# A hybrid decoder trunk on eight cores: half of the mixers' output turned by a DMA through DRAM, and several loads, waits and slots moved

### What does this kernel compute?

```python
def _mixer(h, ...):
    qa, ka, va, hq, hf, hi, hg = jnp.split(h @ w_in, offs, axis=-1)
    ...
    oa = _rms_norm(sliding_window_attention(qa, ka, va, sinks), attn_norm_g)     # 512 wide
    oh, S = _hgrn2(fq, kin, vin, logf, S0)
    oh = _rms_norm(oh, hgrn_norm_g) * jax.nn.silu(hg)                            # 512 wide
    y = jnp.concatenate([oa, oh], axis=-1).astype(h.dtype) @ w_out
    return y, S, nk, nv

def _decoder_layer(x, ...):
    x = _layer_norm(ALPHA * x + 0.5 * _swiglu(x, ffn1_w13, ffn1_w2), ln1_g, ln1_b)
    y, S, nk, nv = _mixer(x, ...)
    x = _layer_norm(ALPHA * x + y, ln2_g, ln2_b)
    x = _layer_norm(ALPHA * x + 0.5 * _swiglu(x, ffn2_w13, ffn2_w2), ln3_g, ln3_b)
```

### Which lines change?

Blocks of units 1 to 8: `oan` is stored by SyncE to a new DRAM buffer `mxd` in slot 9 + 4m and loaded back turned (`dma_start_transpose`) into `mixT[:, 0:4, :]` in slot 10 + 4m, after the previous block's `out_mm`; TensorE's four transposes of `oan` are left out there, ScalarE's copy takes 512 columns in place of 1024, and `out_mm` waits for it only ahead of the fifth matmul. Unit 0 keeps the path by TensorE, with `mix_tr` in slot 20 (was 18) and `out_mm` in slot 23 (was 21), and the steps behind it moved along. ScalarE's `gates(0)` in unit 0 writes small buffers of their own (`eps`) and waits for no store. Loads are moved: two loads of the sample's value cache (`CV`) from ahead of unit 0 into its slots 6 and 8, two of the key cache one block earlier in the last pass, four turned loads of `xbf` from unit 0 into unit 1, and four loads of `Wbig` in unit 2 from slots 1, 3, 5, 7 to 3, 6, 9, 12. The last rows' final step and store are done in two halves of 512 columns, in this order.

```diff
@@ -142,6 +142,7 @@
     x2b = scr("x2b", [NT, D])
+    mxd = scr("mxd", [NT, 512])
     st = ExitStack()
@@ -250,6 +251,7 @@
     ept = [at_off(f"ept{i}", XOFF + 20480 + 8192 + i * 2048, [128, 512], F32) for i in range(2)]
+    eps = [at_off(f"eps{i}", XOFF + 20480 + 8192 + 12288 + i * 512, [128, 128], F32) for i in range(2)]
     ps = [st.enter_context(nc.psum_tensor(f"ps{i}", [128, 512], F32)) for i in range(8)]
@@ -273,6 +275,8 @@
     d_cx = sig("d_cx", 16)
+    d_mxa = sig("d_mxa", 16)
+    d_mta = sig("d_mta", 16)
     d_xt = sig("d_xt", 16)
@@ -667,21 +671,25 @@
             bank(TB, a_t, ("mt", u, m))
-            e.wait_ge(v_m.h, v_m[u, "oan", m])
-            for c in range(4):
-                e.transpose(psb[TB][:, c * 128:(c + 1) * 128], oan[m % 2][:, c * 128:(c + 1) * 128], identb[:])
+            if u == 0:
+                e.wait_ge(v_m.h, v_m[u, "oan", m])
+                for c in range(4):
+                    e.transpose(psb[TB][:, c * 128:(c + 1) * 128], oan[m % 2][:, c * 128:(c + 1) * 128], identb[:])
             e.wait_ge(v_m.h, v_m[u, "orb", m])
...
         def out_mm(u, m):
-            e.wait_ge(a_t.h, a_t["mt", u, m])
+            if u:
+                e.wait_ge(d_mta.h, d_mta[u, m])
             if u == 0:
...
                 for kc in range(8):
+                    if h == 0 and kc == (4 if u else 0):
+                        e.wait_ge(a_t.h, a_t["mt", u, m])
                     i = e.matmul(P[:], lhsT=mixT[:, kc, :], rhs=Wout[:, kc * 1024 + h * 512:kc * 1024 + (h + 1) * 512], start=(kc == 0), stop=(kc == 7))
@@ -774,9 +782,9 @@
                 i.then_inc(p_m.h, p_m.t((0, "o", 0)))
-            if s == 18:
+            if s == 20:
                 mix_tr(0, 0)
-            if s == 21:
+            if s == 23:
                 out_mm(0, 0)
@@ -885,11 +893,11 @@
                     e.wait_ge(v_m.h, v_m[u, "qd", c - 2])
-                elif c == 0:
+                elif c == 0 and u:
                     pk = ROWI[u, "M", 0][3]
...
                     e.wait_ge(d_sb[0].h, d_sb[0][pk])
-                x_ = ept[c % 2]
+                x_ = (ept if u else eps)[c % 2]
                 per = 8 if u == 0 else 64
@@ -976,6 +984,9 @@
             e.wait_ge(v_m.h, v_m[u, "oa", m])
+            if u > 1 or m > 1:
+                pu, pm = (u, m - 2) if m > 1 else (u - 1, m + 2)
+                e.wait_ge(d_mxa.h, d_mxa[pu, pm])
             e.activation(out=oan[m % 2][:], in_=E[0][:], func=AF.Square, accum_out=ssa[:, 0:1]).then_inc(a_m.h, a_m.t((u, "sa", m)))
@@ -1000,7 +1011,8 @@
                 e.wait_ge(p_d.h, p_d[pu, "wo", pm, 1])
-                ev_x(key, mixT[:])
+                e.wait_ge(p_t.h, p_t[key])
+                e.copy(out=mixT[:, 4:8, :], in_=psb[TB][:, 512:1024].rearrange("p (k t) -> p k t", k=4)).then_inc(a_t.h, a_t.t(key))
             w = who(u, s, 7)
@@ -1057,7 +1069,7 @@
                 square_o(0, 0)
-            if s == 19:
+            if s == 21:
                 ev_x(("mt", 0, 0), mixT[:])
@@ -1358,18 +1370,18 @@
             w = who(u, s, 13)
-            if u == 0 and s == 22:
+            if u == 0 and s == 24:
                 w = (0, 0)
...
             w = who(u, s, 14)
-            if u == 0 and s == 23:
+            if u == 0 and s == 24:
                 w = (0, 0)
...
             w = who(u, s, 15)
-            if u == 0 and s == 24:
+            if u == 1 and s == 0:
                 w = (0, 0)
@@ -1423,7 +1435,14 @@
                 ln_a(("T", m), lna, d_lna, None)
-                ln_b(("T", m), lna)
+                if m < 4:
+                    ln_b(("T", m), lna)
+            e.wait_ge(v_r.h, v_r[("T", 4), "A"])
+            e.wait_ge(g_r.h, g_r["T", 4])
+            for h in range(2):
+                hs = slice(h * 512, (h + 1) * 512)
+                e.scalar_tensor_tensor(out=row[0][:, hs], in0=row[0][:, hs], scalar=stat[:, 0, 3:4], in1=lna[:, 1024 + h * 512:1536 + h * 512], op0=ALU.mult,
+                                       op1=ALU.add).then_inc(v_r.h, v_r.t((("T", 4), "B", h)))
 
@@ -1558,8 +1577,8 @@
                 row_store_b(e, (i, m))
-                if i == 4 and m in (2, 3):
-                    q = m - 2
+                if i == 4 and m in (1, 2):
+                    q = m - 1
                     e.dma_start(out=ckb[q][:], in_=ck_in[8 * q:8 * q + 8].rearrange("b w f -> w b f")).then_inc(d_ck[q].h, d_ck[q].t(0))
@@ -1595,11 +1614,6 @@
         e.wait_ge(g_m.h, g_m["cv1"])
-        for g in range(2):
-            if g:
-                e.wait_ge(d_cvl.h, d_cvl[0])
-            e.dma_start(out=CV[:, :, g, 0:64], in_=cv_in[:, :, g * 64:(g + 1) * 64].rearrange("b w f -> w b f")).then_inc(d_cvl.h, d_cvl.t(g))
-        e.wait_ge(p_d.h, p_d[0, "f", 0])
         LOADS = {11: ("M", 0), 15: ("M", 1), 16: ("F", 0), 18: ("F", 1), 19: ("M", 2), 20: ("F", 2), 22: ("F", 3), 23: ("M", 3)}
@@ -1617,6 +1631,12 @@
                         row_load(e, (u,) + L)
+                if u == 0 and s in (6, 8):
+                    g = s // 2 - 3
+                    e.wait_ge(p_d.h, p_d[0, "g", 2 + 3 * g])
+                    if g:
+                        e.wait_ge(d_cvl.h, d_cvl[0])
+                    e.dma_start(out=CV[:, :, g, 0:64], in_=cv_in[:, :, g * 64:(g + 1) * 64].rearrange("b w f -> w b f")).then_inc(d_cvl.h, d_cvl.t(g))
                 if u == 0:
@@ -1635,13 +1655,13 @@
                     row_store_b(e, (u - 1, "M", 3))
-                if u == 1 and s == 0:
+                if u == 1 and s == 1:
                     row_store_b(e, (0, "M", 0))
...
                 w = who(u, s, 14)
-                if u == 0 and s == 23:
+                if u == 0 and s == 24:
                     w = (0, 0)
@@ -1762,11 +1782,31 @@
 
+        def mix_store(u, m):
+            r0 = urow(u, "M", m)
+            e.wait_ge(v_m.h, v_m[u, "oan", m])
+            e.dma_start(out=mxd[r0:r0 + 128, :], in_=oan[m % 2][:]).then_inc(d_mxa.h, d_mxa.t((u, m)))
+
+        def mix_turn(u, m):
+            r0 = urow(u, "M", m)
+            pu, pm = (u, m - 1) if m else ((u - 1, 3) if u > 1 else (0, 0))
+            e.wait_ge(d_mxa.h, d_mxa[u, m])
+            e.wait_ge(p_d.h, p_d[pu, "wo", pm, 1])
+            e.dma_start_transpose(out=mixT[:, 0:4, :], in_=mxd[r0:r0 + 128, :]).then_inc(d_mta.h, d_mta.t((u, m)))
+
         for u in range(NU + 1):
             for s in range(NS if u < NU else 5):
-                for n in RL.get((u, s), ()):
-                    if u or s > 1:
-                        ring_load(n)
+                loads = [n for n in RL.get((u, s), ()) if u or s > 1]
+                for n in loads[:1]:
+                    ring_load(n)
+                w = who(u, s, 10)
+                if w:
+                    mix_turn(*w)
+                for n in loads[1:]:
+                    ring_load(n)
+                w = who(u, s, 9)
+                if w:
+                    mix_store(*w)
                 if 18 <= s <= 21:
@@ -1783,8 +1823,8 @@
                     x2_tr(*w)
-                if u == 0 and 6 <= s <= 9:
-                    m = s - 6
+                if u == 1 and s < 4:
+                    m = s
                     if m == 0:
@@ -1796,9 +1836,9 @@
                         e.dma_start(out=dst_[:, 0:120, :], in_=src_[:, 8:128, :]).then_inc(d_cc[w_].h, d_cc[w_].t(0))
-                if u == 2 and s in (1, 3, 5, 7):
-                    q = s // 2
-                    if s == 1:
+                if u == 2 and s in (3, 6, 9, 12):
+                    q = s // 3 - 1
+                    if q == 0:
                         e.wait_ge(p_d.h, p_d[1, "d", 3, 1])
@@ -1854,8 +1894,12 @@
                     ring_load(n)
-        for m in range(5):
+        for m in range(4):
             row_store(e, ("T", m))
+        for h in range(2):
+            e.wait_ge(v_r.h, v_r[("T", 4), "B", h])
+            e.dma_start(out=ROWI["T", 4][2][:, h * 512:(h + 1) * 512], in_=row[0][:, h * 512:(h + 1) * 512]).then_inc(
+                d_st[0].h, d_st[0].t(("T", 4) if h else ("T", 4, "a")))
         last = {}
...
             last[b] = key
```

### What does the profiler show before the change?

One profiled execution on the slowest core, in us unless ns is written; L12 is line 12 of the kernel. 1 busy time (PEld: TensorE's weight loads), 2 busy tenths in 40 slices (PEclk: granted clock), 3 DMA queues, 4 the chain that ended last, 5 costly groups with the idle time before them and its releaser, 6 DMA issues.

```text
span 2529.3 us, 42915 instructions; the slowest of 8 cores (2517.6 to 2529.3 us)
## 1 busy us (share of the span) xinstructions
PE 2461.4 (97%) x14704; PEld 1315.9 (52%) x14704; DVE 1191.0 (47%) x2083; ACT 771.8 (31%) x1285; POOL 401.1 (16%) x581
## 2 busy tenths in 40 slices
PE   7999999999997999999999999999999999999997
PEld 4757576665753444444444444444444444444573
DVE  1242423324243554664564664654744754745624
ACT  2112121111214224334344244244154253253120
POOL 1020101102021120220210311301301301202201
PEclk9999999999998999999999999999999999999999
DMA  9969955666688974576555654664565566464531
GB/s 169 178 149 150 215 84 81 112 76 136 81 196 201 269 196 158 153 210 223 154 169 181 167 172 139 167 181 148 139 195 170 135 181 165 131 186 140 171 101 59
DMA packets 197615, 397.72 MB, mean 157 GB/s; under 512 B 90960, under 2 KB 109520, under 8 KB 195152
## 3 DMA queue, kind: packets, MB, share of 16 engines
q1 hardware_dynamic: 162320, 290.42, 38.8%
q0 software_dynamic: 35088, 104.58, 24.1%
HBM read 340.77 MB, written 111.41 MB: 179 GB/s over the span
## 4 chain that ended last, share of the span: by engine, by line
PE 93%; DMA 3%; SPq 1%; issue 1%; ACT 1%; DVE 1%; POOL 0%; POOLq 0%; DVEq 0%; another core or an unknown queue 0%; ACTq 0%
PE ps L463 24%; PE ps L467 24%; PE ps L478 24%; PE ps L531 7%; PE ps L685 5%; PE ps L542 4%; PE ps L616 1%; PE ps L492 1%; DMA row<-wout 1%; PE ps L629 1%; PE ps L550 1%; SPq L1818 1%; DMA xs<-xin 1%; DMA W13R<-w13a 0%; PE ps L452 0%
## 5 line engine op out<-in xcount | busy, mean ns | idle before, releaser
L463 PE MATMUL ps<-Xu,ring 128*128 128x512 bf16 x1584 | 377.5, 381 | 21.9 <-DMA ring<-scr_w13a 8.2
L467 PE MATMUL ps<-Xu,ring 128*128 128x512 bf16 x1584 | 375.0, 380 | 0.0
L478 PE MATMUL ps<-Wbig,hT 128*128 128x512 bf16 x1584 | 353.9, 381 | 0.0
L1144 DVE TENSOR_TENSOR hT<-tg,ps 128x512 bf16<-128x512 f32 x198 | 136.0, 687 | 325.9 <-PE ps L467 287.6
L463 PE MATMUL ps<-Xp,W13R 128*128 128x320 bf16 x1760 | 277.0, 301 | 5.5 <-DMA W13R<-w13a 4.1
L1144 DVE TENSOR_TENSOR hTp<-silp,ps 128x320 bf16<-128x320 f32 x220 | 106.9, 487 | 360.7 <-PE ps L467 360.7
L467 PE MATMUL ps<-Xp,W13R 128*128 128x320 bf16 x1760 | 276.2, 300 | 0.0
L478 PE MATMUL ps<-Wbig,hTp 128*128 128x512 bf16 x1232 | 269.8, 379 | 0.0
L467 PEld LDWEIGHTS ps<-Xu,ring 128*128 128x128 bf16 x1584 | 155.2, 98 | 188.0 <-issue 2.0
L463 PEld LDWEIGHTS ps<-Xu,ring 128*128 128x128 bf16 x1584 | 149.4, 98 | 194.6 <-issue 31.6
L478 PEld LDWEIGHTS ps<-Wbig,hT 128*128 128x128 bf16 x1584 | 152.3, 98 | 175.5 <-issue 2.7
(11 more groups left out here) (175 smaller groups left out, 2444.8 us busy)
## 6 DMA issues: line engine op xcount, KB each, us to landing
ring<-scr_w13b SPq DMA_DIRECT2D x176, 512.0 KB, 3.7
ring<-scr_win SPq DMA_DIRECT2D x92, 512.0 KB, 5.2
ring<-scr_w13a SPq DMA_DIRECT2D x44, 512.0 KB, 4.9
x1d<-row SPq DMA_DIRECT2D x33, 512.0 KB, 4.3
row<-x1d POOLq DMA_DIRECT2D x33, 512.0 KB, 4.7
x2d<-row SPq DMA_DIRECT2D x33, 512.0 KB, 6.1
row<-x2d POOLq DMA_DIRECT2D x33, 512.0 KB, 5.6
y<-row SPq DMA_DIRECT2D x33, 512.0 KB, 5.5
```

The source lines that it names most:

```text
L463: i = e.matmul(P[:, 0:hi - lo], lhsT=W[:, o + kc * 256:o + kc * 256 + 128], rhs=X[:, kc, lo:hi], start=(kc == 0), stop=(kc == 7))
L467: i = e.matmul(P[:, 0:hi - lo], lhsT=W[:, o + kc * 256 + 128:o + kc * 256 + 256], rhs=X[:, kc, lo:hi], start=(kc == 0), stop=(kc == 7))
L478: i = e.matmul(P[:], lhsT=H[:, j, m * 128:(m + 1) * 128], rhs=Wbig[:, j * 1024 + h * 512:j * 1024 + (h + 1) * 512], start=(j == 0), stop=( ...
L1144: e.tensor_tensor(out=dst, in0=bufs[SILB[kg]][:, 0:N], in1=ps[BANK[ku]][:, 0:N], op=ALU.mult).then_inc(v_d.h, v_d.t(ku))
```

### What were the times without the change?

| what | value |
|---|---|
| timed runs, median (lowest to highest) | 2682.57 us (2555.39 to 2707.86) |
| the profiled execution's own time | 2530.88 us |
| its span, slowest core | 2529.3 us |
| spans of the eight cores | 2517.6 to 2529.3 us |
| mean granted TensorE clock, by core | 0.991 to 0.994 |
| TensorE busy | 2461.4 us, 97% |
| VectorE, ScalarE, GpSimd busy | 1191.0, 771.8, 401.1 us |
| DMA moved | 397.72 MB, mean 157 GB/s |

### What happened to the run time?

Run time went down by 0.63%.

| | before | changed |
|---|---|---|
| time, median | 2533.87 us | 2516.99 us |
| ratio, 95% interval | | 0.9937 (0.9923 to 0.9950) |
| the profiled execution's span, slowest core | 2529.3 us | 2511.7 us |
| span, mean of the eight cores | 2522.9 us | 2507.1 us |
| granted TensorE clock, by core | 0.991 to 0.994 | 0.993 to 0.996 |

The kernel is 16 us shorter (0.0063 × 2533.87; 13 to 20 us by the interval), half of the forecast 32. (Six cores for the busy time, as the records of cores 2 and 4 lack some 200 matmuls. The times are medians of 15 runs of each kernel; the 2682.57 us shown earlier was the median of three. All ratios in this document leave out the runs in which a die ran slower at a lower granted clock.) The two parts of the fall, 10.4 us busy and 6.2 us of waits, make 16.6 us, beside the 15.8 us by which the mean span fell.

The account below looks back on a forecast made before the run. TensorE was taken to bound the kernel; 12.6 us of transposes, 18 of waits and 1 at the end made about 32 us, and 2555 less 32 gave about 2520 us, 8 times in 10 between 2490 and 2665.

Parts of the forecast that it names:

- TensorE bounds the kernel, so only its own work and its gaps count: Whole kernel: TensorE busy 2461.4 of 2529.3 us, with the chain of waits on it for 93%.
- Each transpose priced at 98 ns, 12.6 us for 128: Attention half: 132 transposes cost TensorE 13.0 us busy; taking away 128 removes 12.6 us from the path.
- Half to all of five single waits to go, 18 us of 24.1: TensorE's waits at moved loads or slots: qT, KT (8.4 us together) and orb go, two ring-piece waits halve; about 18 us.
- 1 us at the end: End of the kernel: the halved last step and store may bring 1 us.
- Extra DMA traffic on SyncE's queue harmless, against a rival that had TensorE starve 3 us per block: 32 stores, 32 turned loads: short delays hidden; rival: 96 us over 32 blocks, about 2590 us (slower by over 2%: 0.06).
- The forecast time of 2520 us: Whole kernel's timed run: 2555 us, the lower of the earlier timed runs, less 32, about 2520 us.

### Why the direction was right and the sum twice the gain

The change made the kernel 16 us shorter (ratio 0.9937, 0.9923 to 0.9950): TensorE lost transposes worth 7.0 us, its waits fell by 6.2 us (7.1 less in unit 0, 0.9 more elsewhere), and 3.0 us of slow matmuls behind the waits went with them, 16.2 us together. The forecast had 12.6 us for the transposes, 18 for the waits and 1 for the end, 32 in all. The largest miss is the waits: those for `qT` and for the first ring piece of the feed-forward in unit 0 were taken one by one, although what is saved at the first is waited at the second, behind SyncE's queue. The second is the price of a transpose, 98 ns forecast and 55 ns measured.

**TensorE bounds the kernel, so only its own work and its gaps count: held.** The mean span fell by 15.8 us; TensorE's busy time fell by 10.4 and its waits by 6.2. ScalarE's busy time fell by 14.0 us, and the sum needs none of it.

**Each transpose priced at 98 ns, 12.6 us for 128: failed.** The number was read off the group's busy time. In a group of four short matmuls that time includes the tail of the last one, during which the next matmuls already run. The chain of waits gives 0.22 us for four. With the transposes done five times over the kernel took 28.6 us longer for 512 more, 56 ns each; with the new route alone on the old kernel it was 5 us shorter (2.5 to 7.3), not 12.6, and TensorE's waits in all had not grown to explain the gap (49.2 us after 50.7). The Trainium skill, "TensorE: Matmul & The Clock Gate", section "Step-by-step: what each phase is for", says the same of the drain: a matmul's drain overlaps the next one's fill, and the gap between matmuls is N cycles. The trace agrees, with 55 ns for 128 columns. The Trainium skill's section "Back-to-back issue gap" on the same page puts a stream of short matmuls with weight loads at about 81 ns each, which would be an estimated 41 us for the 512; the measured 28.6 us decides against it here.

**Half to all of five single waits to go, 18 us of 24.1: failed.** The five are TensorE's waits for the first ring piece of the feed-forward in unit 0 (`scr_w13a`), for `qT`, `orb` and `KT`, and for a ring piece of `scr_win` in unit 2. As means of the eight cores they were 18.5 us and are 11.1, 7.3 less; all waits together fell by 6.2, as that for the turned rows of `x2b` grew by 1.0. One went as forecast: orb's (3.8 us on average), by two slots of delay, and with it the slow matmuls behind it. KT's 2.9 us stayed to the tenth. It is not the gate that KT waits for: ScalarE copies it behind `log_f(0)`, ahead of which ScalarE is idle for 2.6 us in both kernels, waiting for VectorE's `lbv`. The waits for qT and the ring piece in unit 0 were taken as independent, and are not. In SyncE's queue, 32 stores of 4 KB stand ahead of the ring's loads and take 11 us (even cores) to 15 us (odd cores) to issue, so TensorE arrives earlier and waits longer: qT went from 5.7 us to 0, scr_w13a from 4.5 to 6.9. With the gate's wait put back into the changed kernel the two came to 6.1 us instead of 6.9, and the time was the same (ratio 0.9933 beside 0.9937). The gates' own buffer bought nothing that the interval shows, then. The 3.3 us of the two that did go came from the other moves. With them SyncE's eight loads of the states, which stand ahead of the small stores, took 4.6 us less to issue (17.9 to 13.3 us). Which of the moved loads does that stays open, as none was tried by itself. With the small stores moved behind the ring's first loads, the wait was 0.1 us and the kernel 7 us shorter again (0.9909). In unit 2, where the `Wbig` loads were moved, scr_win went from 1.6 to 1.3 us and x2b from 3.7 to 4.7. No run moved `Wbig` alone; x2b took 2.9 to 4.1 us in the three kernels with the loads in their old slots and 3.9 to 5.7 in the five with the new ones, so a cost is likely, but not shown.

**The sizes were also read off one core.** On the slowest core the ring piece's wait was 8.2 us; the mean of the eight cores was 4.5, with 1.0 on the least. The slowest is an odd core, where the small stores take 4 us longer to issue than on an even one.

**1 us at the end: failed.** From the last matmul to the end were 13.6 us, now 13.7. Two half steps take VectorE 0.75 and 0.66 us where one took 1.28, and from the last step to the end of the span were 8.1 us in both kernels.

**Extra DMA traffic on SyncE's queue harmless, against a rival that had TensorE starve 3 us per block: held.** With the route alone the waits were 49.2 us after 50.7. The turned loads land in 4.5 us and are issued two slots ahead.

**The forecast time of 2520 us came closer than its sum, and that is luck.** It was 2555 less 32 us, rounded. The base was 21 us above the 2533.87 us measured for the kernel before, and the gain 16 us too large; the two errors nearly cancel, and the changed kernel took 2516.99 us.

**A term the prediction lacked: a wait costs more than its length.** With the moved loads, slots and gate buffers alone, the route by TensorE kept, no matmul is removed, and yet TensorE's busy time fell by 3.0 us (ratio 0.9962). Behind orb's wait of 4.0 us, the next matmuls ran slowly, as the chain of the kernel before shows (core 1); the same 66 matmuls took 2.15 us more than the next 66:

```profile
886.73 0.58 PE ps L672 x4
...
887.75 16.39 PE ps L478 x66
...
904.14 3.45 PE ps L685 x16
907.59 14.24 PE ps L478 x66
```

In the changed kernel, without the wait:

```profile
884.14 0.22 PE ps L677 x4
...
884.59 14.24 PE ps L482 x66
```

The granted clock tells the same. Before, it was 0.50 to 0.51, the level of 1.2 GHz, until 892 us, and then 1.00, 2.4 GHz. (The columns are start and end, us, busy time of TensorE, its weight loads, VectorE, ScalarE and GpSimd, granted clock, DMA share, GB/s; core 1.)

```profile
886.00:888.00 2.00, 1.27 (x10) 1.02 (x11) 2.00 (x5) 0.16 (x1) 1.16 (x2) 0.50 1.03 202
890.00:892.00 2.00, 2.00 (x6) 0.76 (x5) 0.78 (x2) 0.00 (x0) 1.79 (x3) 0.51 1.02 317
892.00:894.00 2.00, 2.00 (x11) 0.88 (x9) 1.09 (x1) 0.00 (x0) 0.23 (x1) 1.00 1.02 424
```

The mean of the whole stretch rose from 0.91 before to 1.00 in the changed kernel:

```profile
860.00:900.00 40.00, 35.97 (x177) 16.82 (x175) 16.22 (x26) 5.72 (x9) 12.97 (x15) 0.91 0.94 289
```

```profile
860.00:900.00 40.00, 40.00 (x195) 18.64 (x194) 16.56 (x27) 2.49 (x4) 12.06 (x15) 1.00 0.94 287
```

### What carries over to other kernels?

Price a short group of matmuls by the chain of waits (start to next start), not by the busy time of its row; for groups of four 128-column matmuls the row here read 98 ns where the path paid 55. Before adding up single waits, look whether they lie ahead of the same queue: here a wait removed upstream went to the next one behind that queue, and the gain appeared only when that one went too. A queue can be late by issuing alone: many tiny DMAs ahead of a load that the bottleneck needs cost as much as a slow transfer, and moving them was worth 7 us here, nearly half of what the whole change brought.

### What did the runs show of the hardware?

- On the odd cores SyncE takes 0.46 us for each 4 KB store that it issues (0.42 us and 0.04 us to the next), on the even cores 0.34 us (0.295 and 0.04), in both kernels. 32 such stores held its queue for about 15 us and about 11 us; on core 1 DMA moved 87 GB/s meanwhile. The issue of a turned load of 128x512 takes 1.19 us (median, core 1).
- After waits of 4.0 and 8.2 us, TensorE's next matmuls ran at about half speed: after the longer, eight matmuls of 512 columns took 3.34 us and the next eight 1.73, with a mean granted clock of 0.68 in the 5 us around them; after the shorter, the clock was 0.50 to 0.51 and then 1.00. A wait of 4.0 us cost 2.7 us more behind it (2.15 us in 66 matmuls, and 0.57 us in the eight transposes ahead of them, 0.58 + 0.43 against 0.22 + 0.22).
- 32 stores and 32 turned loads of 128 KB, 8.4 MB in all, raised TensorE's waits by nothing that the eight cores' mean shows.
